# Row lists of the experts of a routed layer: one-hots of two factors (8 and 16 values) in place of one-hots of 128 places

## What was changed

For experts 1 to 15 the place s, counted from 0 to 127, is written as 16a + b. VectorE makes, for all tokens and experts at once, a one-hot of a (`high_hot`, 8 values) and one of b (`low_hot`, 16 values); GpSimd multiplies the first with the token numbers (`high_id`). TensorE then adds up the products of the two one-hots over the tokens, 8 products of 16 weight columns and 8 moving columns for each expert (`find_rest`), after the second gate chunk of expert 0. A further product (`spread_rest`, after the fourth chunk) repeats the 16 rows on 128 partitions, and VectorE picks on each partition the column of its own a (`name_rest`) and writes the lists of all 15 experts at once. Expert 0 keeps its one-hot of 128 places. Two constants, `low_row` and `high_of`, are made earlier. The diff, without the placing of the buffers:

```diff
...
@@ -280,8 +293,8 @@
     high_slot = lambda e, kind, i, first=False: (stream(e, kind, first) + i) % NH_W
     EARLY = NH_W
     BY_POOL = 3
-    MARKED = 6
     TOP_STEPS = 2 * (CAP // 8) - 1 + 2 + 14 + 4
+    FACTOR_STEPS = TOP_STEPS + 4 + 2 + 4
 
     def wait_past(eng, signal, value):
 
@@ -555,11 +568,14 @@
             pool.wait_ge(sem["chosen_ready"], 1)
             nc.gpsimd.indirect_dma_start(xg[:], None, n_scr, bass.IndirectOffsetOnAxis(ap=id_gather[:, 0:1], axis=0)
                                          ).then_inc(sem["gathered"], 16)
+            pool.wait_ge(sem["top_step"], FACTOR_STEPS)
+            nc.gpsimd.tensor_tensor(high_id[:].rearrange("p t e a -> p t (e a)"), high_hot[:].rearrange("p (t e) a -> p t (e a)", e=E),
+                                    id_of[:].rearrange("p (t o) -> p t o", o=1).broadcast_to((P, NT, E * NA)), ALU.mult
+                                    ).then_inc(sem["one_hot_ready"], 1)
             keep_gate(0, 1)
             pool.wait_ge(sem["xgT_h_ready"], 1)
-            pool.wait_ge(sem["chosen_ready"], MARKED + 1)
+            pool.wait_ge(sem["chosen_ready"], 3)
             gather(1, sem["id_ready"], 1)
-            pool.wait_ge(sem["chosen_ready"], E + 1)
             with pool.Fori(2, E) as e:
                 keep_gate(e - 1, e)
                 pool.wait_ge(sem["xgT_h_ready"], e)
@@ -1065,6 +1081,9 @@
             v.tensor_reduce(plain_row[:], plain_low[:], AX.X, ALU.add).then_inc(sem["consts_ready"], 1)
             dve.wait_ge(sem["consts_ready"], 3)
             v.tensor_copy(count_up[:], plain_up[:]).then_inc(sem["consts_ready"], 1)
+            dve.wait_ge(sem["consts_ready"], 4)
+            v.tensor_scalar(low_row[:], count_up[:, 0:NLOW], float(-NLOW), None, ALU.add).then_inc(sem["consts_ready"], 1)
+            v.tensor_reduce(high_of[:], ident[:].rearrange("p (a b) -> p a b", b=NLOW), AX.X, ALU.add).then_inc(sem["consts_ready"], 1)
             v.tensor_tensor(id_of[:], id_base[:], plain_row[:].broadcast_to((P, NT)), ALU.subtract).then_inc(sem["consts_ready"], 1)
             def keep_turned(t):
                 dve.wait_ge(sem["xn_turned"], 2 * t + 2)
@@ -1168,25 +1187,30 @@
             step(v.scalar_tensor_tensor(place_of[:], bank(3)[:, 0:2 * NT * E].rearrange("p (t e) -> p t e", e=E), 1.0, masks[:], ALU.add, ALU.mult))
             step(v.tensor_tensor(slot_of[:], place_of[:, 0:NT, :], place_of[:, NT:2 * NT, :], ALU.add))
 
-            def mark(e):
-                wait_past(dve, sem["ids_done"], e - NHOT + 1)
-                v.tensor_tensor(one_hot[e % NHOT][:], count_up[:].rearrange("p (o s) -> p o s", o=1).broadcast_to((P, NT, CAP)),
-                                slot_of[:, :, e:e + 1].broadcast_to((P, NT, CAP)), ALU.is_equal).then_inc(sem["one_hot_ready"], 1)
-
-            def name_rows(e):
-                dve.wait_ge(sem["ids_done"], e + 1)
-                if e == 0:
-                    v.tensor_copy(id_gather[:], bank(4)[:, 0:1]).then_inc(sem["chosen_ready"], 1)
-                v.tensor_copy(tok_id[:, e:e + 1], bank(4 + e % 4)[:, e:e + 1]).then_inc(sem["chosen_ready"], 1)
-
-            dve.wait_ge(sem["consts_ready"], 5)
+            dve.wait_ge(sem["consts_ready"], 7)
             for i in range(2):
                 dve.wait_ge(n_stored[i], PER_SLOT)
-            mark(0)
-            for e in range(1, MARKED):
-                mark(e)
-                name_rows(e - 1)
-            name_rows(MARKED - 1)
+            v.tensor_tensor(one_hot[:], count_up[:].rearrange("p (o s) -> p o s", o=1).broadcast_to((P, NT, CAP)),
+                            slot_of[:, :, 0:1].broadcast_to((P, NT, CAP)), ALU.is_equal).then_inc(sem["one_hot_ready"], 1)
+            dve.wait_ge(sem["ids_done"], 1)
+            v.tensor_copy(id_gather[:], bank(4)[:, 0:1]).then_inc(sem["chosen_ready"], 1)
+            v.tensor_copy(tok_id[:, 0:1], bank(4)[:, 0:1]).then_inc(sem["chosen_ready"], 1)
+
+
+            slots = slot_of[:].rearrange("p t e -> p (t e)")
+            each = lambda ap, n: ap.rearrange("p (c o) -> p c o", o=1).broadcast_to((P, NT * E, n))
+            over = lambda ap, n: ap.rearrange("p (o a) -> p o a", o=1).broadcast_to((P, NT * E, n))
+            v.tensor_copy(spread_low[:], ident[0:NLOW, 0:NLOW].rearrange("p (o b) -> p o b", o=1).broadcast_to((NLOW, NA, NLOW))).then_inc(sem["top_step"], 1)
+            steps[0] += 1
+            v.tensor_scalar(at_least[:, :, NA:NA + 1], slot_of[:].rearrange("p t (e o) -> p (t e) o", o=1), 0.0, None, ALU.mult).then_inc(sem["top_step"], 1)
+            steps[0] += 1
+            step(v.tensor_tensor(at_least[:, :, 0:NA], each(slots, NA), over(count_up[:, 0:CAP:NLOW], NA), ALU.is_ge))
+            v.tensor_tensor(high_hot[:], at_least[:, :, 0:NA], at_least[:, :, 1:NA + 1], ALU.subtract).then_inc(sem["top_step"], 1)
+            steps[0] += 1
+            step(v.tensor_reduce(sixteens[:], at_least[:, :, 0:NA], AX.X, ALU.add))
+            step(v.scalar_tensor_tensor(low_count[:], sixteens[:], float(-NLOW), slots, ALU.mult, ALU.add))
+            v.tensor_tensor(low_hot[:].rearrange("p t e b -> p (t e) b"), each(low_count[:], NLOW), over(low_row[:], NLOW),
+                            ALU.is_equal).then_inc(sem["one_hot_ready"], 1)
             dve.wait_ge(sem["gate5_ready"], 2)
 
             def split(e, kind, i, first=False):
@@ -1236,12 +1260,14 @@
                     if i == 3:
                         expert_out(e - 1)
 
-            def more_ids(lo, hi):
-                for e in range(lo, hi):
-                    mark(e)
-                    if e > lo:
-                        name_rows(e - 1)
-                name_rows(hi - 1)
+            def name_rest():
+                dve.wait_ge(sem["ids_done"], 2)
+                v.tensor_copy(by_low[:, NA:E * NA], bank(4)[0:NLOW, NA:E * NA]).then_inc(sem["one_hot_ready"], 1)
+                dve.wait_ge(sem["ids_done"], 3)
+                step(v.tensor_tensor(met[:, 1:E, :], bank(5)[:, NA:E * NA].rearrange("p (e a) -> p e a", a=NA),
+                                     high_of[:].rearrange("p (o a) -> p o a", o=1).broadcast_to((P, E - 1, NA)), ALU.mult))
+                step(v.tensor_reduce(met_id[:, 1:E], met[:, 1:E, :], AX.X, ALU.add))
+                v.tensor_copy(tok_id[:, 1:E], met_id[:, 1:E]).then_inc(sem["chosen_ready"], 1)
 
             dve.wait_ge(sem["xg_turned"], 2)
             for k in range(KD // 2, KD):
@@ -1256,10 +1282,9 @@
                 v.tensor_tensor(xgT_l[0][:, part, :], xgT[:, part, :], xgT_h[0][:, part, :].bitcast(F32), ALU.subtract).then_inc(done, 1)
             for i in range(BY_POOL, EARLY):
                 split(0, "g", i, first=True)
-            more_ids(MARKED, MARKED + 4)
+            name_rest()
             for i in range(EARLY, CHUNKS):
                 split(0, "g", i, first=True)
-            more_ids(MARKED + 4, E)
             for i in range(CHUNKS):
                 split(0, "u", i, first=True)
             expert(1, 1, before_first=True)
@@ -1531,7 +1556,7 @@
             nc.tensor.transpose(bank(4)[:, 0:QUAD], least_wide[:], ident[0:QUAD, 0:QUAD]).then_inc(sem["sel_turned"], 1)
             keep_warm(3)
             pe.wait_ge(sem["top_step"], TOP_STEPS + 4)
-            pe.wait_ge(sem["consts_ready"], 5)
+            pe.wait_ge(sem["consts_ready"], 7)
             places = bank(3)[:, 0:2 * NT * E].rearrange("p (t e) -> p t e", e=E)
             mm(places, lower[:], masks[:], start=True, stop=False)
             for t in range(2 * NT - 1):
@@ -1540,18 +1565,25 @@
                           start=False, stop=(t == 2 * NT - 2))
             last.then_inc(sem["sel_turned"], 1)
 
-            def find_ids(e):
-                pe.wait_ge(sem["one_hot_ready"], e + 1)
-                if e >= 4:
-                    pe.wait_ge(sem["chosen_ready"], e - 2)
-                for t in range(NT):
-                    last = mm(bank(4 + e % 4)[:, e:e + 1], one_hot[e % NHOT][:, t, :], id_of[:, t:t + 1], start=(t == 0), stop=(t == NT - 1))
+            keep_warm(6)
+            pe.wait_ge(sem["one_hot_ready"], 1)
+            for t in range(NT):
+                last = mm(bank(4)[:, 0:1], one_hot[:, t, :], id_of[:, t:t + 1], start=(t == 0), stop=(t == NT - 1))
+            last.then_inc(sem["ids_done"], 1)
+            keep_warm(20)
+
+            def find_rest():
+                pe.wait_ge(sem["one_hot_ready"], 3)
+                pe.wait_ge(sem["chosen_ready"], 2)
+                for e in range(1, E):
+                    for t in range(NT):
+                        last = mm(bank(4)[0:NLOW, e * NA:(e + 1) * NA], low_hot[:, t, e, :], high_id[:, t, e, :], start=(t == 0), stop=(t == NT - 1))
                 last.then_inc(sem["ids_done"], 1)
 
-            keep_warm(6)
-            for e in range(MARKED):
-                find_ids(e)
-                keep_warm(2)
+            def spread_rest():
+                pe.wait_ge(sem["one_hot_ready"], 4)
```

(27 more changed lines are left out.)

## The computation

```python
def expert_choice_ffn(h, w_router, w_gate, w_up, w_down):
    cap = CAPACITY_FACTOR * n // N_EXPERTS                     # 128
    aff = jax.nn.softmax((h @ w_router).astype(jnp.float32), axis=-1)
    gate, idx = lax.top_k(jnp.swapaxes(aff, 1, 2), cap)        # 128 tokens of each expert
    xg = jax.vmap(lambda hb, ib: hb[ib])(h, idx)               # gathered rows
    hid = silu(xg @ w_gate) * (xg @ w_up)                      # per expert, width 2048
    y = (hid @ w_down) * gate
    return scatter_add(y, idx)
```

## Where the time went without the edit

| what | before |
|---|---|
| time, median of 3 runs (us) | 1702.85 (1702.68 to 1703.05) |
| profiled execution: time, span (us) | 1702.8, 1701.1 |
| TensorE products busy | 1627.8 us, 96% of the span |
| VectorE busy | 1388.9 us, 82% |
| ScalarE busy | 1205.3 us, 71% |
| GpSimd busy | 217.0 us, 13% |
| chain that ended last | PE 86%, DVE 8% |

### Profiler output for the unedited kernel

One profiled execution on the slowest core, in us unless ns is written; L12 is line 12 of the kernel. 1 busy time (PEld: TensorE's weight loads), 2 busy tenths in 40 slices (PEclk: granted clock), 3 DMA queues, 4 the chain that ended last, 5 costly groups with the idle time before them and its releaser, 6 DMA issues.

```text
span 1701.1 us, 21949 instructions
## 1 busy us (share of the span) xinstructions
PE 1627.8 (96%) x7915; PEld 1335.4 (79%) x7915; DVE 1388.9 (82%) x1106; ACT 1205.3 (71%) x1088; POOL 217.0 (13%) x154
## 2 busy tenths in 40 slices
PE   4899999997999889999999999999999999999995
PEld 1788788886787768888888888888888888888884
DVE  2777888789524799889888898998888989888896
ACT  3688878886213267778777777787778777877774
POOL 0400000003002210210201202102012021020010
PEclk7999999999999989999999999999999999999998
DMA  9324443433748469999999999999999999999995
GB/s 348 99 81 130 152 140 110 144 124 107 254 156 349 186 246 391 377 368 408 374 386 396 366 405 379 364 411 371 389 390 364 405 382 367 404 371 395 379 367 208
DMA packets 107655, 512.08 MB, mean 301 GB/s; under 512 B 11434, under 2 KB 37704, under 8 KB 56400
## 3 DMA queue, kind: packets, MB, share of 16 engines
q1 hardware_dynamic: 99968, 483.39, 73.0%
q0 software_dynamic: 7632, 27.92, 5.8%
HBM read 479.76 MB, written 31.52 MB: 301 GB/s over the span
## 4 chain that ended last, share of the span: by engine, by line
PE 86%; DVE 8%; SPq 2%; ACT 2%; issue 1%; DMA 0%; POOL 0%; ACTq 0%; DVEq 0%; POOLq 0%
PE psum L1579 14%; PE psum L1571 14%; PE psum L1573 14%; PE psum L1627 6%; PE psum L1625 6%; PE psum L1632 6%; PE psum L1308 6%; PE psum L1309 5%; PE psum L1310 5%; PE psum L1612 2%; PE psum L1416 2%; PE psum L1417 2%; PE psum L1418 2%; SPq L304 1%; DVE act_l L908 1%
## 5 line engine op out<-in xcount | busy, mean ns | idle before, releaser
L1195 DVE TENSOR_TENSOR part_l<-raw,part_h 128x2048 fp32r<-128x2048 f32 x381 | 849.7, 2285 | 58.1 <-ACT part_h L585 57.1
L585 ACT ACTIVATE part_h<-raw 128x2048 fp32r<-128x2048 f32 x384 | 720.8, 1917 | 163.8 <-PE psum L1579 93.0
L1571 PE MATMUL psum<-part_h,xgT_h 128*128 128x512 f32 x1024 | 285.2, 395 | 1.5 <-DVE xgT_l L1256 1.2
L1579 PE MATMUL psum<-part_l,xgT_h 128*128 128x512 f32 x1024 | 281.0, 391 | 0.6 <-DVE part_l L1195 0.5
L1573 PE MATMUL psum<-part_h,xgT_l 128*128 128x512 f32 x1024 | 280.3, 391 | 0.0
L1579 PEld LDWEIGHTS psum<-part_l,xgT_h 128*128 128x128 f32 x1024 | 192.6, 188 | 42.3 <-DVE part_l L1195 1.8
L1573 PEld LDWEIGHTS psum<-part_h,xgT_l 128*128 128x128 f32 x1024 | 193.0, 188 | 40.8
L1571 PEld LDWEIGHTS psum<-part_h,xgT_h 128*128 128x128 f32 x1024 | 189.9, 189 | 38.3 <-DVE xgT_l L1256 1.4
L1625 PE MATMUL psum<-part_h,hidT_h 128*128 128x512 f32 x512 | 157.9, 390 | 1.4 <-DVE hidT_l L1207 1.4
L1627 PE MATMUL psum<-part_h,hidT_l 128*128 128x512 f32 x512 | 157.7, 389 | 0.0
L1632 PE MATMUL psum<-part_l,hidT_h 128*128 128x512 f32 x512 | 136.9, 389 | 0.0
(11 more groups left out here) (268 smaller groups left out, 2224.7 us busy)
## 6 DMA issues: line engine op xcount, KB each, us to landing
raw<-in_exp_w_gate_dram SPq DMA_DIRECT2D x128, 1024.0 KB, 6.9
raw<-in_exp_w_up_dram SPq DMA_DIRECT2D x128, 1024.0 KB, 6.6
raw<-in_exp_w_down_dram SPq DMA_DIRECT2D x128, 1024.0 KB, 9.2
ada_piece<-in_ada_w_dram SPq DMA_DIRECT2D x16, 1024.0 KB, 6.5
ada_buf<-in_ada_w_dram SPq DMA_DIRECT2D x8, 1024.0 KB, 13.0
u_raw<-in_a_w_in_dram SPq DMA_DIRECT2D x10, 512.0 KB, 3.8
g_raw<-in_a_w_in_dram SPq DMA_DIRECT2D x10, 512.0 KB, 8.6
y_scr<-y_h POOLq DMA_DIRECT2D x10, 512.0 KB, 3.8
```

The lines of the kernel that those rows point to most:

```text
L585: return nc.scalar.activation(dst, src, ACT.Identity)
L1195: v.tensor_tensor(part_l[slot][:], raw[slot][:], part_h[high][:].bitcast(F32), ALU.subtract).then_inc(sem["part_l_ready"], 1)
L1571: mm(dst, xgT_h[slot][:, i, :], wh[:, f, :], start=(i == 0), stop=False)
L1579: last = mm(dst, xgT_h[slot][:, i, :], wl[:, f, :], start=False, stop=(i == CHUNKS - 1))
```

## Measured

Run time stayed within half a per cent, down by 0.49%.

| | before | after |
|---|---|---|
| time, median of 5 runs (us) | 1702.80 (1702.17 to 1703.05) | 1694.36 (1693.48 to 1695.43) |
| profiled execution: time, span (us) | 1702.8, 1701.1 | 1693.48, 1691.7 |
| TensorE products busy (us) | 1627.8 | 1626.0 |
| VectorE busy (us) | 1388.9 | 1379.7 |

The ratio is 0.9951, with a 95% interval of 0.9939 to 0.9962: 8.4 us faster, and more than the 0.2% within which the prediction calls a time the same.

What follows compares the result with a forecast made beforehand. The prediction took TensorE to set the end, so time won before the experts run is kept. It summed 8.2 us in the first expert and 0.7 us ahead of it to 8.9 us, giving 1694.0 us, range 1690.5 to 1699.5.

Steps and rivals of the forecast that it cites:

- TensorE sets the end, so time won in the first expert is kept: Once the experts run, TensorE is busy 200.00 of 200 us at full clock, so time won before should reach the end.
- The first expert gets 8.2 us shorter: First product to next expert's first: 43.7 + 0.9 + 5.6 = 50.2 us in place of 58.4.
- The small products: Under the first expert's gate chunks: 120 products at 44 ns each, 5.3 us, the price taken from eight old ones in 0.35 us.
- The reason given for it: In the first expert, near 14 us is row lists standing in one-hots of 1.2 us each; the change takes ten late ones out.
- The stretch in front of the first expert gets 0.7 us shorter: Before the first expert: gather gains 0.6 to 0.9 us without a second one-hot ahead of the first list; 0.7 us counted.
- GpSimd's product slowing VectorE's steps a little: Before the first expert, GpSimd's product beside VectorE's factor steps may slow them a little; no size given.
- The steps themselves: VectorE's factors, from 568.5 to 575.2 us, cost about 6.6 us by the one-hot rate of 1024 elements in 1.2 us.
- The sum: Whole kernel: 8.9 us gained, the gap kept to the end, giving 1694.0 us.
- the 164 ns that each of the old ones lasts: Rival, first expert: each small product costs 164 ns, not 44; 14.4 us more, 1708 us; chance of slower 0.06.
- A fall of the clock at the small products: Rival, first expert: if the clock falls during the small products, some 3 us come back; no separate chance given.

## Afterwards

### Why the prediction was right, and where two of its terms missed

**The main cause.** The kernel before lost its time in the first expert because VectorE and TensorE waited for each other in turn: VectorE stood 7.44 us for products placed behind the sixth gate chunk, then TensorE stood 0.32 to 0.85 us before five of the last six lists, then ran products at half clock, 4.3 us for what takes 2.3 us at full clock. The new order ends that. With the old one-hots kept and only placed apart the kernel took 1695.44 us, ratio 0.9956 (0.9943 to 0.9970); the change took 1694.36 us, ratio 0.9951 (0.9939 to 0.9962). The factors with their products late, after the sixth and seventh gate chunk, took 1698.99 us, ratio 0.9972 (0.9961 to 0.9982). So the placing alone brings nearly all, the factors alone about half, and together they bring little more than the placing, if anything: the two intervals overlap.

**TensorE sets the end, so time won in the first expert is kept: right.** In the 200 us from 860 us on it is busy 200.00 us at full clock before and after, and the 8.6 us by which the second expert starts earlier are still 8.6 us at the last scatter. The time fell by 8.4 us.

**The first expert gets 8.2 us shorter: right in kind, 1.1 us too small.** It went from 58.4 to 49.1 us, 9.3 us. The small products were put at 44 ns each, 5.3 us in all; 120 of them took 3.15 us, 26 ns each. The 44 ns were 0.35 us over eight old products, but that 0.35 us holds once the 164 ns that the last product lasts: the eight started (0.35 - 0.164) / 7 = 27 ns apart, and by that 120 would have been put at some 3.3 us. From start to start the 120 new ones were (3.15 - 0.166) / 119 = 25 ns apart. The Trainium skill, "TensorE: Matmul & The Clock Gate", section "Wait — 56ns, not 53.3ns?", says that start to start never drops below about 25 ns however few columns a product has; the trace agrees with its 25 ns. About 1.1 us in the stage was not in the sum: the first product group took 1.62 us in place of 0.91 at a lowered clock, and the first group after each list product took 0.2 us longer.

**The reason given for it: incomplete.** The prediction counted the one-hots as work taken off the path. They were on the path only because of their places: with all ten still made, but placed apart, TensorE stood 1.5 us in all for VectorE's first two up splits, and the stage took 49.7 us.

**The stretch in front of the first expert gets 0.7 us shorter: wrong in sign.** From the end of `slot_of`, the places of the tokens in the lists, to the first product it took 12.03 us, 0.4 us longer than the 11.64 before. The list of expert 0 did come 0.6 us sooner, no longer behind a second one-hot. But GpSimd's instruction that issues the gather lasted 2.29 us beside VectorE's factor steps, against 1.21 us beside one-hots and 1.04 us with VectorE idle; with the steps moved behind the gather the stretch took 10.68 us. (That kernel's time was 1695.19 us, ratio 0.9951, no better than the change: in the profiles its end, from the last scatter on, took 1.9 us longer.) The rows came later, TensorE stood 2.14 us for them, and its clock fell to a mean of 0.91 from 569 to 578 us. The prediction allowed for GpSimd's product slowing VectorE's steps a little, and not for these steps slowing the gather. The steps themselves took 7.6 us and not 6.6, `at_least` by itself 2.02 us where one-hots of as many elements take 1.2. The Trainium skill, "SBUF — State Buffer", section "SBUF: two separate sides", says that a shared port pair is an exclusive lock between GpSimd and VectorE, for VectorE in its two-port modes or, against a GpSimd instruction that reads there, with two operands in SBUF, and that GpSimd cannot write a DMA's descriptors while a two-port operation of VectorE runs. Two ends in the trace look like such a lock: the gather's instruction ended 0.06 us after VectorE's subtraction, and a small VectorE step ended 0.16 us after GpSimd's product. One does not: a one-hot has two operands in SBUF as well, and in the kernel before the gather's instruction ended 0.28 us before the one-hot beside it. So it is shown that VectorE's factor steps lengthened the instruction, and not shown that this lock did it; which of the steps held the gather was not tried apart.

**The sum.** Predicted 8.9 us, measured 8.4: the stretch in front came out 1.1 us worse and the first expert 1.1 us better than put down, so the forecast of 1694.0 us is nearer than its terms are. That the two misses cancel is luck.

**The rivals.** A small product did not cost the 164 ns that each of the old ones lasts (the new ones last 166 ns), since its neighbours overlap it. A fall of the clock at the small products did not happen where the change put them, after the second gate chunk: the clock was 1.00 from 585 to 592 us. With them after the sixth chunk it was 0.52 from 600.0 to 603.4 us, right behind them, and cost 1.7 us. Why there and not here, the runs don't tell.

### What to carry to other kernels

When two engines wait for each other inside a bound stage, first ask whether the same work in another order would hide: here moving the products and the one-hots between the splits was worth 7.8 us, and a better algorithm on top of it about 1 us, less than the runs of one kernel differ. A chain of short VectorE steps beside a GpSimd gather may not be free; look at how long the gather's own issuing instruction lasts. Do not take the price of a small product from a short run divided by its count, as the last one's full length is in it; take the distance between starts. When a stall ends, add the products that run slower behind it: a fifth of the 9.3 us won in this stage was the clock.

### What the runs showed of the hardware that was not expected

- 120 products of 16 weight columns and 8 moving columns, in fp16, started 25 ns apart, though each lasted about 166 ns.
- `at_least`, a comparison of 1024 elements whose second operand is every sixteenth value of a row, took 2.02 us beside the gather and 2.13 us with GpSimd idle, so this is its own cost; one-hots of 1024 elements took 1.2 us. Its output also lies in rows of 8 with one place between them, and which of the two costs the time was not tried.
- The last expert's clock was 1.00 from 1640 to 1660 us in the profile of the change and 0.83 in that of the kernel with the factor steps behind the gather, whose last expert is the same code, and the end was about 2 us longer there. Whether it also differs between executions of one kernel, no profile here shows.
